# Hybrid decoder layer on eight cores: the gate third of the modulation as row sums on VectorE, and a reshaped end

## Chip, cores, metric

One Trainium2 chip, one program on all 8 cores. The time is the device time of the slowest core in microseconds (us). Three runs of the kernel before gave 373.61, 374.58 and 375.04 us, median 374.58 us.

## What is computed

One inference step of a one-layer mixer over a prompt of 2048 tokens and 8 sample tokens, width 1024. Cut to what matters:

```python
mod = silu(c) @ w_ada + b_ada            # (1024) @ (1024 x 3072); one c for the prompt, one per sample
shift, scale, gate = split(mod, 3)
h = rmsnorm(x) * norm_g * (1 + scale) + shift
z = h @ w_in                             # v (512 columns) and 26 tiles of 128 columns
y = concat(pool(z), dilated_attn(z), conv(z), window_attn(z)) * silu(gate_paths)   # 1152 wide
x = x + gate * (y @ w_out)
out = rmsnorm(x) * final_g
```

The change touches how `gate` is computed (for the prompt and for the core's sample token), when the rows of `w_out` are scaled with it, and how the last residual and the last norm are cut.

## The kernel before, in words

Every core owns 256 prompt tokens and one sample token, and computes keys and values of all tokens that its tokens look at, so no core waits for another. Products of the big matrices are made in three fp32r passes (high times high, high times low, low times high), lines L708 to L710: ScalarE casts a high part (`raw_high`, L1096), VectorE subtracts it for the low part (`raw_low`, L1365). Each engine has its own list of instructions, in the order of the loops in its block, and runs it strictly in that order; semaphores join them.

The stages:

1. Start. SyncE loads `w_ada` in 12 pieces of 1 MB (`ada_load`), `x` in 11 tiles of rows, and `w_v`. TensorE multiplies the pieces of `w_ada` with silu(c) (`strips`, L722): the shift and scale thirds are strips 0 to 3, the gate third is strips 4 and 5. `part` adds each gate strip to `mod`, `spread` (L740) broadcasts the prompt's gate over the partitions with a matmul, ScalarE's `gate_chunk` copies it to `gate_bc`, and `sample_row` (L745) with two copies on VectorE fills `gate_s`, the sample's gate on one partition.
2. Values. For each of 11 row tiles TensorE transposes x (L755) and multiplies with `w_v` (`values`); the results go through `v_dram` and are read back later in the layouts that attention wants.
3. Projections. 26 weight tiles t in the order of `PROJ`: dk0 dq0 dk1 dq1 dk2 dq2 sk0 sq0 sq1 pu0 pg0 pu1 ... For each tile TensorE runs one to four groups of 24 matmuls (8 blocks of rows in three passes) into the banks 0 and 1 in turn. Group n may start only when group n-2 has been emptied (`emptied(pe, n - 2)`). VectorE's program of a tile is: `raw_low` of the tile two ahead, then `shift_column` (the bias column `zb`, L1414 or L1416), then its evacuations; ScalarE's evacuations wait for `zb`. The read-back of the values (13 DMAs, `v_load`, L649) is issued by GpSimd when tile 4 (dk2, the last dilated key tile) is done; they land in the memory that held the activations of the keys. GpSimd then adds a bias to the window values (`svt`, L670, L672) when all 13 have landed.
4. Slots. 10 pairs of attention heads (6 dilated, 4 window) in slots 1 to 10. In the same slots each of the nine 128-row blocks of `w_out` is loaded, multiplied with `gate_bc` on VectorE (`scale_out`, L1375), cast on ScalarE, and split on VectorE (`raw_low`, two slots later). `scale_slot` says which slot scales block k: 1, 2, 2, 3, 4, 5, 6, 7, 8.
5. End. `out_part(b, n, k0, k1)` multiplies token block b with column half n of `w_out`. The sample's row is gathered onto one partition by `sample_out` (L990) and finished there on one partition; the last token half (b=1, n=1) is 27 matmuls 512 wide, then residual (L1723), squares (L1254), root (L1259), reciprocal and one multiplication of 1024 columns (L1718), then the store.

SyncE's queue of loads runs strictly in order: `raw_load(r)` waits until the buffer's earlier tile has been split, so a late `raw_low` also delays the loads.

## Time and profile before

| what | value |
|---|---|
| median of three runs | 374.58 us |
| time of the profiled execution | 373.17 us |
| its span (slowest core, core 4) | 371.4 us |
| spans of cores 0 to 7 | 364.2, 370.9, 362.5, 366.4, 371.4, 363.9, 369.3, 367.0 us |
| busy TensorE / VectorE / ScalarE / GpSimd | 90% / 46% / 38% / 9% of the span |
| mean granted TensorE clock of core 4 | 0.970 |

The span runs from the first to the last instruction of a core; the time of an execution holds 1.8 us more than the longest span. The profile's page shows core 4. "Idle before" a row is the time for which that engine stood still ahead of it, with what released it. A granted clock of 1.00 is 2.4 GHz, 0.50 is 1.2 GHz.

### The profile page before, as it was taken

How to read it: one execution, taken by the hardware profiler on the slowest of the kernel's cores; microseconds unless marked ns; L12 is line 12 of the kernel's file. 1: busy time of each engine (PE TensorE's matmuls, PEld its weight loads, DVE VectorE, ACT ScalarE, POOL GpSimd, SP SyncE). 2: the span in 40 equal slices, each digit the busy share in tenths (PEclk: the TensorE clock that was granted, in tenths of full speed). 3: DMA queues.
4: the chain of work that ended last, by engine and by line, in shares of the span. 5: the costliest groups of instructions: out<-in, count | busy, mean ns of one | idle time of the engine just before them, and what ended most of it. 6: DMA issues, size and time to landing. Idle time of an engine off the chain costs nothing.

```text
span 371.4 us, 6060 instructions; the slowest of 8 cores (362.5 to 371.4 us)
## 1 busy us (share of the span) xinstructions
PE 333.4 (90%) x2505; PEld 278.7 (75%) x2505; DVE 171.5 (46%) x318; ACT 141.2 (38%) x249; POOL 32.8 (9%) x47
## 2 busy tenths in 40 slices
PE   0576799999999999997999997998999999879992
PEld 0236689777669799997999897967877778657682
DVE  1036737445231131401345744446347788892352
ACT  1217534334131041312334326213436777882231
POOL 0004110010010020008006000010000000200000
PEclk9996899999999999999899998998999999999999
DMA  7999971587731051007995992310301323520002
GB/s 163 287 324 354 307 275 46 165 296 252 277 101 57 2 205 58 0 2 230 302 345 178 67 227 96 115 59 2 112 3 58 116 63 111 178 94 2 2 0 113
DMA packets 18276, 52.40 MB, mean 141 GB/s; under 512 B 2719, under 2 KB 3032, under 8 KB 18120
## 3 DMA queue, kind: packets, MB, share of 16 engines
q1 hardware_dynamic: 15448, 43.35, 36.4%
q0 software_dynamic: 2800, 8.65, 9.0%
q8 instruction: 20, 0.33, 0.4%
q14 instruction: 8, 0.07, 0.1%
HBM read 47.45 MB, written 4.57 MB: 140 GB/s over the span
## 4 chain that ended last, share of the span: by engine, by line
PE 80%; DVE 5%; ACT 5%; DMA 5%; issue 3%; SPq 1%; ACTq 0%; DVEq 0%
PE psum L708 19%; PE psum L709 18%; PE psum L710 18%; PE psum L856 5%; PE psum L913 5%; PE psum L870 4%; DMA x_in<-x_rows 3%; PE psum L722 3%; PE psum L755 2%; DMA w_raw<-w_tiles 1%; PE psum L926 1%; DVE w_lo L1365 1%; DVE x_in L1323 1%; PE psum L882 1%; ACT gate_bc L1056 1%
## 5 line engine op out<-in xcount | busy, mean ns | idle before, releaser
L708 PE MATMUL psum<-h_hi_b,w_hi 128*128 128x260 f32 (+3 forms) x288 | 87.3, 303 | 4.2 <-ACT q L1137 2.3
L709 PE MATMUL psum<-h_lo_b,w_hi 128*128 128x260 f32 (+3 forms) x288 | 86.3, 300 | 0.0
L710 PE MATMUL psum<-h_hi_b,w_lo 128*128 128x260 f32 (+3 forms) x288 | 86.0, 299 | 0.0
L708 PEld LDWEIGHTS psum<-h_hi_b,w_hi 128*128 128x128 f32 x288 | 56.1, 195 | 6.3 <-ACT q L1137 2.5
L709 PEld LDWEIGHTS psum<-h_lo_b,w_hi 128*128 128x128 f32 x288 | 56.2, 195 | 0.0
L710 PEld LDWEIGHTS psum<-h_hi_b,w_lo 128*128 128x128 f32 x288 | 56.2, 195 | 0.0
L1365 DVE TENSOR_TENSOR w_lo<-w_raw,w_hi 128x1024 fp32r<-128x1024 f32 x26 | 32.2, 1242 | 42.1 <-ACT w_hi L1096 32.3
L1096 ACT CAST w_hi<-w_raw 128x1024 fp32r<-128x1024 f32 x26 | 27.1, 1047 | 28.3 <-PE psum L710 16.8
L722 PE MATMUL psum<-ada,c_silu 128*32 128x512 f32 x96 | 15.2, 752 | 10.4 <-DMA ada<-w_ada 10.4
L708 PE MATMUL psum<-wv_hi,h_hi_a 128*128 128x384 f32 x40 | 15.6, 389 | 6.5 <-DVE h_lo_a L1343 5.9
L1183 ACT ACTIVATE lg<-lg,stats 128x1024 f32<-128x1024 f32 (+1 forms) x20 | 19.1, 954 | 4.6 <-DVE stats L1533 4.6
L708 PE MATMUL psum<-wv_hi,h_hi_b 128*128 128x512 f32 (+1 forms) x48 | 20.1, 419 | 0.0
L709 PE MATMUL psum<-wv_lo,h_hi_b 128*128 128x512 f32 (+1 forms) x48 | 18.9, 395 | 0.0
L710 PE MATMUL psum<-wv_hi,h_lo_b 128*128 128x512 f32 (+1 forms) x48 | 18.9, 393 | 0.0
L870 PE MATMUL psum<-consts,lg 128*128 128x128 f32 (+1 forms) x128 | 18.3, 281 | 0.4 <-ACT p_t L1196 0.4
L1198 ACT COPY p_t<-psum 128x1024 f32<-128x1024 f32 x12 | 12.1, 1010 | 13.7 <-PE psum L870 13.7
L1533 DVE CUSTOM_DVE_ANT_0 lg<-psum,consts 128x1024 f32<-128x1024 f32 x12 | 14.2, 1223 | 5.0 <-PE psum L856 5.0
L1056 ACT ACTIVATE gate_bc<-x_in 128x1024 f32<-128x1024 f32 (+1 forms) x11 | 11.6, 1056 | 12.6 <-DMA x_in<-x_rows 12.6
L856 PE MATMUL psum<-kd,q 64*32 64x128 f32 (+4 forms) x216 | 15.2, 364 | 1.0 <-DVE stats L1533 1.0
L870 PEld LDWEIGHTS psum<-consts,lg 128*128 128x128 f32 (+1 forms) x128 | 13.4, 139 | 3.2 <-issue 2.8
L1139 ACT ACTIVATE kd<-psum,zb 128x320 f32<-128x320 f32 (+2 forms) x7 | 3.5, 503 | 31.3 <-PE psum L710 29.9
L722 PEld LDWEIGHTS psum<-ada,c_silu 128*32 128x32 f32 x96 | 2.7, 122 | 16.8 <-issue 12.6
(242 smaller groups left out, 591.3 us busy)
## 6 DMA issues: line engine op xcount, KB each, us to landing
w_raw<-w_tiles SPq DMA_DIRECT2D x26, 512.0 KB, 7.0
ada<-w_ada SPq DMA_DIRECT2D x12, 1024.0 KB, 10.2
x_in<-x_rows SPq DMA_DIRECT2D x10, 512.0 KB, 11.8
w_raw<-w_out SPq DMA_DIRECT2D x9, 512.0 KB, 3.4
consts<-const SPq DMA_DIRECT2D x1, 1947.0 KB, 12.4
v<-v_dram POOLq DMA_DIRECT2D x4, 384.0 KB, 11.3
v<-v_dram POOLq DMA_DIRECT2D x1, 1536.0 KB, 21.7
v_dram<-v_stage POOLq DMA_DIRECT2D x5, 256.0 KB, 3.5
```

The costliest lines, as they stand in the source:

```text
L708: pe.matmul(out, hi, mhi, start=start, stop=False)
L709: pe.matmul(out, hi, mlo, start=False, stop=False)
L710: return pe.matmul(out, lo, mhi, start=False, stop=stop)
L722: m = pe.matmul(psum[32 * c:32 * c + 32, 7 if j < 4 else 6, :], c_silu[:, 4 * r + c, :], ada[ADA_BUF[n]][:, c, :], start=(r == 0), stop=(r ...
L856: m = pe.matmul(psum[r0:r1, b, at:at + k_.shape[-1]], q_, k_, start=True, stop=True)
L870: m = pe.transpose(psum[0:w, 4 + x // 512, x % 512:x % 512 + P], lg[s % 3][:, x:x + w], ident)
L913: m = pe.matmul(o, v, pt, start=(x == 0), stop=(x == last))
L1056: nc.scalar.activation(junk_x[0:rows, :], x_in[i % 5][0:rows, :], ACT.Square, accum_out=small[0:rows, i:i + 1]).then_inc(sumsq, 1)
L1096: nc.scalar.copy(dst, raw).then_inc(raw_hi, 1)
L1183: nc.scalar.activation(lg[s % 3][:, 0:u.width], lg[s % 3][:, 0:u.width], ACT.Exp, scale=-1.0, bias=stats[:, c:c + 1], accum_out=stats[:, c ...
L1365: dve.tensor_tensor(dst, raw, hi.bitcast(F32), ALU.subtract).then_inc(raw_split, 1)
L1533: dve.tensor_tensor_reduce(out=lg[s % 3][:, 0:u.width], in0=src, in1=u.off, scale=u.slope, scalar=neg_sink[:, u.head:u.head + 1] if u.swa ...
```

## The change

Strips 4 and 5, `part`, `spread`, `gate_chunk` and `sample_row` are gone. The gate third of `w_ada` is loaded in four pieces of 1 MB into buffers that are free during the key tiles (`gate_load`), and VectorE forms, piece by piece, the sum over the eight 128-row blocks of block times silu(c), for the sample (`sum_s`) and for the prompt (`sum_p`): 32 instructions of 128x512 (`gate_sum`), eight each in tiles 0, 2, 4 and 6. What is left is a sum over the 128 partitions: `spread_gate`, two matmuls 512 wide with ones for the prompt and four of 256 columns for the sample, in tile 8. `gate_complete` adds the bias from preloaded rows. The bias of the window values moves from GpSimd to VectorE in tile 8 (`window_values`), the bias of the own values to VectorE in slot 8 (`own_values`). The loads of the sample's cache move on GpSimd's queue from tile 0 to behind the stores of the keys. The blocks of `w_out` are scaled in slots 1, 1, 2, 2, 3, 4, 5, 5, 6. The sample's row stays on four groups of 32 partitions, 256 columns each, and `sample_out` becomes one small matmul. The last token half is cut into two quarters of 256 columns.

```diff
         def scale_slot(k):
-            return 1 + k if k < 2 else k
+            return (1, 1, 2, 2, 3, 4, 5, 5, 6)[k]
...
-        ADA_ORDER = (2, 3, 0, 1, 4, 5)
+        ADA_ORDER = (2, 3, 0, 1)
+        W_GATE_BUF = (0, 1, 2, 0)
...
+            def gate_load(g):
+                if g == 0:
+                    sp.wait_ge(h_ready, 9)
+                if g == 1:
+                    sp.wait_ge(group_done, 11)
+                if g == 2:
+                    sp.wait_ge(vb_mm, 1)
+                    for b in range(2):
+                        sp.wait_ge(v_stored[b], v_stores(11 + (11 + b) % 2))
+                if g == 3:
+                    sp.wait_ge(gate_summed, 8)
+                sp.dma_start(w_gate[W_GATE_BUF[g]][:], wv[:, 4 * (g % 2):4 * (g % 2) + 4, 512 * (4 + g // 2):512 * (5 + g // 2)]
+                             ).then_inc(w_gate_loaded[W_GATE_BUF[g]], 16)
...
             for r in range(6, RAWS):
+                if r in (6, 8, 10):
+                    gate_load(r // 2 - 2)
+                if r == 11:
+                    gate_bias_load()
                 raw_load(r)
...
+            def spread_gate():
+                one = consts[:, C_ONE:C_ONE + 1]
+                for x in range(2):
+                    pe.wait_ge(gate_summed, 16 * x + 16)
+                    pe.matmul(bank(7 - x), one.broadcast_to([P, P]), sum_p[:, half(x)], start=True, stop=True).then_inc(bc_done, 1)
+                for c in range(4):
+                    m = pe.matmul(psum[32 * c:32 * c + 32, 5, 0:256], one.broadcast_to([P, 32]),
+                                  sum_s[:, 256 * c:256 * c + 256], start=True, stop=True)
+                m.then_inc(bc_done, 1)
...
             for t in range(NT):
                 project(t)
                 if t == 0:
                     spread_shift()
-                    for j in range(4, 6):
-                        sample_row(j)
+                if t == GATE_AT_TILE:
+                    spread_gate()
...
-                out_part(1, 1, 0, Y)
+                out_part(1, 1, 0, Y, 0, 256)
+                pe.wait_ge(res_ready, 2)
+                out_part(1, 1, 0, Y, 256, 512)
...
+            def gate_sum(g, c):
+                if c == 0:
+                    gate_tile_ready(dve, g)
+                x = half(g // 2)
+                for n, total in enumerate((sum_s, sum_p)):
+                    first = g % 2 == 0 and c == 0
+                    done = 8 * g + 2 * c + n
+                    w, scale = w_gate[W_GATE_BUF[g]][:, c, :], c_silu[:, 4 * (g % 2) + c, n:n + 1]
+                    if first:
+                        ins = dve.tensor_scalar(total[:, x], w, scale, None, ALU.mult)
+                    else:
+                        dve.wait_ge(gate_summed, done - 1)
+                        ins = dve.scalar_tensor_tensor(total[:, x], w, scale, total[:, x], ALU.mult, ALU.add)
+                    ins.then_inc(gate_summed, 1)
+
+            def gate_complete():
+                for x in range(2):
+                    dve.wait_ge(bc_done, x + 1)
+                    if x == 0:
+                        dve.wait_ge(gate_bias_loaded, 32)
+                    dve.tensor_tensor(gate_bc[:, half(x)], gate_bc[:, half(x)], bank(7 - x), ALU.add)
+                dve.wait_ge(bc_done, 3)
+                link(dve.tensor_tensor(gate_s[:], gate_s[:], psum[:, 5, 0:256], ALU.add))
+
+            GATE_TILES = (0, 0, 0, 0, 2, 2, 2, 2, 4, 4, 4, 4, 6, 6, 6, 6)
...
+            def window_values():
+                dve.wait_ge(v_loaded, 16 * 13)
+                dve.tensor_tensor(svt[:, 0:5, :], svt[:, 0:5, :], vb[:, 384:512].unsqueeze(1).broadcast_to([P, 5, P]),
+                                  ALU.add).then_inc(v_shifted, 1)
+                dve.tensor_tensor(svt[0:64, 5, :], svt[0:64, 5, :], vb[0:64, 384:512], ALU.add).then_inc(v_shifted, 1)
...
                 for n in of_tile[t]:
                     if not by_act(n):
                         evac(n)
+                        for g, c in steps[:2] if n != of_tile[t][-1] and t else ():
+                            gate_sum(g, c)
+                        steps = steps[2:] if n != of_tile[t][-1] and t else steps
                 if t == 0:
                     dve.wait_ge(vb_mm, 1)
...
                 if t == 0:
                     raw_low(4 + 2)
+                if t == last_tile("sq"):
+                    window_values()
+                for g, c in steps:
+                    gate_sum(g, c)
+                if t == GATE_AT_TILE:
+                    gate_complete()
```

`GATE_AT_TILE` is tile 8 (sq1). At the end ScalarE now takes the root of the last squares with the sum of the others as its bias, and it and VectorE each scale one half of the last 128 rows.

## Rows read from the trace of the kernel before

**Rows 1.** Chain that ended last, core 4: start us, length us, engine, output, line

```profile
90.90 0.91 PE psum L740 x2
...
98.25 1.85 PE psum L722 x16
...
105.83 0.86 PE psum L740 x2
...
128.62 1.82 PE psum L745 x4
...
346.33 1.82 PE psum L990 x8
```

**Rows 2.** Timeline of TensorE, first matmuls of tile 1 and of tile 2's two first groups

```profile
130.36 0.39 PE L708 MATMUL psum<-h_hi_b,w_hi 128*128 128x260 f32 x1
...
133.34 0.32 PE L708 MATMUL psum<-h_hi_b,w_hi 128*128 128x354 f32 x1
...
137.24 0.33 PE L708 MATMUL psum<-h_hi_b,w_hi 128*128 128x354 f32 x1
```

**Rows 3.** Timelines of VectorE and ScalarE in tile 1

```profile
131.60 2.36 DVE L1365 TENSOR_TENSOR w_lo<-w_raw,w_hi 128x1024 fp32r<-128x1024 f32 x2 [0.46 <-ACT w_hi L1096]
133.88 0.15 DVE L1414 TENSOR_TENSOR zb<-psum,consts 128x1 f32<-128x1 f32 x1
...
134.13 0.81 ACT L1139 ACTIVATE q<-psum,zb,consts 128x256 f32<-128x256 f32 x1 [1.60 <-DVE zb L1414]
```

**Rows 4.** Timeline of VectorE in the convolution

```profile
245.99 0.48 DVE L1479 SCALAR_TENSOR_TENSOR y_t<-z_c,conv_w,y_t 128x256 f32<-128x256 f32 x1
246.39 0.21 DVE L1480 SCALAR_TENSOR_TENSOR y_t<-state_z,conv_w,y_t 128x1 f32<-128x1 f32 x1
```

**Rows 5.** Timeline of GpSimd, reading the values back

```profile
167.03 4.79 POOL L649 DMA_DIRECT2D v<-v_dram  x7 [34.16 <-PE psum L710]
...
197.71 1.57 POOL L670 TENSOR_TENSOR svt<-svt,vb 128x640 f32<-128x640 f32 x1 [22.45 <-DMA dec_vn<-v_dram]
```

**Rows 6.** Timeline of VectorE in tiles 6 and 8

```profile
181.09 0.59 DVE L1452 TENSOR_SCALAR sk<-psum,zb 128x354 f32<-128x354 f32 x1 [3.03 <-PE psum L710]
...
187.05 0.15 DVE L1414 TENSOR_TENSOR zb<-psum,consts 128x1 f32<-128x1 f32 x1
```

**Rows 7.** TensorE's wait in tile 6; then stretch, length, granted clock, DMA share, GB/s

```profile
175.47 0.66 PE L708 MATMUL psum<-h_hi_b,w_hi 128*128 128x354 f32 x1 [2.25 <-ACT q L1137]
...
176.00:178.00 2.00, 0.50 0.97 366
```

**Rows 8.** DMA queues from 160 to 200 us: packets, MB, share of 16 engines

```profile
q1 hardware_dynamic: 1440, 5.24, 37.9%
q0 software_dynamic: 1136, 3.71, 32.3%
```

**Rows 9.** The later of the rows 5 on core 6

```profile
200.92 1.57 POOL L670 TENSOR_TENSOR svt<-svt,vb 128x640 f32<-128x640 f32 x1 [24.70 <-DMA dec_vn<-v_dram]
```

**Rows 10.** Slots 7 to 9: timelines of VectorE and TensorE; engines' busy time 322 to 328

```profile
320.87 1.69 DVE L1578 SCALAR_TENSOR_TENSOR y_t<-gates,vb_small,y_t 128x128 f32<-128x128 f32 x1
...
325.13 1.24 PE L913 MATMUL psum<-p_t,svt 128*64 128x128 f32 x16 [1.40 <-ACT p_t L1196]
...
330.47 1.24 PE L913 MATMUL psum<-p_t,svt 128*64 128x128 f32 x16 [0.96 <-DVE gate_r L1564]
...
322.00:328.00 6.00, 4.54 (x52) 2.94 (x50) 5.97 (x13) 4.03 (x12) 1.05 (x2) 1.00 0.82 317
```

In the last of these rows the columns are the stretch, its length, the busy time of TensorE, of its weight loads, of VectorE, ScalarE and GpSimd, the granted clock, the DMA share and GB/s.

**Rows 11.** Chain that ended last, its end

```profile
364.86 0.70 DVE resid L1723
365.58 0.73 ACT junk_o L1254 x2
366.53 0.30 ACT small L1259
367.05 1.28 DVE resid L1718
```

More of the change, by code:

```diff
@@ L983, in out_part, with sample_squares @@
                     m.then_inc(out_mm, 1)
-            def sample_out():
-                pe.wait_ge(row_parts, 1)
-                pe.wait_ge(pt_copied, NU)
-                for c in range(4):
-                    m = pe.matmul(psum[0:1, 4 + c // 2, 256 * (c % 2):256 * (c % 2) + 256], ident[:, 32 * c:32 * c + 1],
-                                  s_part[:], start=True, stop=True)
-                m.then_inc(ys_mm, 1)
+            def sample_squares():
+                pe.wait_ge(sq_done, 1)
+                pe.matmul(psum[:, 7, 256:257], consts[:, C_ONE:C_ONE + 1].broadcast_to([P, P]), small[:, 40:41],
+                          start=True, stop=True).then_inc(sample_sum, 1)
             def slot(j):
@@ L1268, in _ @@
-            root(1, P, 36)
-            for n in range(2):
-                square_half(4 + n, P, resid[:, 1, half(n)], 34 + n)
-            root(2, P, 37)
+            act.wait_ge(res_ready, 1)
+            nc.scalar.activation(junk_o[:, 0:256], r_s[:], ACT.Square, accum_out=small[:, 40:41]).then_inc(sq_done, 1)
+            split_high(3)
+            act.wait_ge(sample_sum, 1)
+            nc.scalar.activation(small[:, 44:45], psum[:, 7, 256:257], ACT.Sqrt, scale=1.0 / (32 * D),
+                                 bias=eps).then_inc(fstd_ready, 1)
@@ new lines, in _ @@
+            for n in range(2):
+                square_half(1 + n, P, resid[:, 0, half(n)], 32 + n)
+            root(1, P, 36)
+            square_half(3, P, resid[:, 1, half(0)], 34)
+            square_quarter(4, 0, 35)
+            square_quarter(5, 1, 37)
+            act.wait_ge(sq_done, 6)
+            act.wait_ge(root_bias, 1)
+            nc.scalar.activation(small[:, 39:40], small[:, 37:38], ACT.Sqrt, scale=1.0 / D, bias=small[:, 38:39]).then_inc(
+                fstd_ready, 1)
+            act.wait_ge(y_scaled, 1)
@@ L1667, in _ @@
                 shift_column(t)
+                steps = [(g, c) for g in range(4) for c in range(4) if GATE_TILES[4 * g + c] == t]
                 for n in of_tile[t]:
```

208 lines of the change are left out of this document (100 added, 108 removed).

## The prediction, made before the changed kernel ran

> **What bounds the kernel now.** First the cores: all eight run the same list, core 4 ended last with a granted clock of 0.970, so no core is held back by another and the page of core 4 is the one to read. Then the page's busy times: TensorE is busy in nine tenths of the span, every other engine in less than half. Then the chain of waits: four fifths of it is TensorE, so an instruction taken from TensorE is worth its length, and work on VectorE costs nothing until TensorE has to wait for it. The question for each step is therefore which instruction of TensorE would wait, and for what. Timelines by engine answer it; I read those of tiles 0 to 10 and of slots 6 to 10, the DMA queues around the read-back of the values, and the same places on the other cores.
>
> **The sum is made on core 4's profiled execution,** 373.17 us, which is 1.41 under the median of the runs (374.58).
>
> *1. Taken from TensorE at the front.* Two strips of 1.85 each (one stands in the rows), two spreads of 0.91 and 0.86, the two sample rows 1.82 [rows 1]: 7.29 us. All stand on the chain and TensorE is never idle from tile 0 of the values to tile 1, so all of it counts: -7.3. The 4 MB of `w_ada` are moved, not saved, and no wait on TensorE hung on them.
>
> *2. Eight sums on VectorE in tile 0.* A product-and-sum of 256 columns is followed by the next instruction after 0.40 us [rows 4]; the trace has none of 512 with both inputs in SBUF. With one column per 1.04 ns for the added 256 that makes 0.67 us; bounds are 0.40 (no slower than 256) and 0.80 (twice that). Eight of them are 5.3 us. They stand behind `raw_low` of tile 2 and ahead of `raw_low` and `zb` of tile 1. Tile 1's matmuls began at 130.36, tile 2's at 133.34 and those of its second group at 137.24 [rows 2], so the second group can start 6.9 after tile 1 began. It needs the bank of tile 1, emptied by ScalarE behind `zb`. Before, `zb` came 3.5 after the start of tile 1 and ScalarE took about 1.1 from there [rows 3], in time. Now: the split of tile 2's weights ends at +2.0, the sums at +7.3, the split of tile 3's (half of the 2.36 of [rows 3]) at +8.4, and ScalarE is done at about +9.4. TensorE waits 2.4. In the trace a wait of 2.25 us was followed by a stretch of 2 us at a granted clock of 0.50, the lower of the two levels (1.2 GHz) [rows 7], and the clock was down in part of the stretches beside it: about 1.4 lost. I add it: +3.8. Bounds: 0 (at 0.40 us the sums end 2.2 earlier and the wait is all but gone) and 5.0. The sums of tiles 2 and 4 come four at a time, 2.7 us, behind evacuations of groups that are each as long as the 3.9 of [rows 2] or little less: hidden, 0; without that cover 2.7 each.
>
> *3. Tiles 6 to 10, counted from 167.0, where tile 4 was done and GpSimd began the read-back* [rows 5]. Tile 6's last evacuation began at +14.1 and tile 8's `zb` came at +20.0 [rows 6]. The eight sums of tile 6 all stand behind that evacuation, because its last group is VectorE's. With 5.3 for them, then split, `zb` of tile 7, split, `zb` of tile 8, VectorE reaches `window_values` at about +24.8. TensorE meanwhile ends tile 8 at +20.0, does `spread_gate` (a 512-wide fp32 matmul is 0.86 to 0.91 [rows 1]; the four of 256 run beside each other, 0.45: together 2.2), waits 0.3 for tile 7's bank, and does both groups of tile 9 until +28.5. `window_values` waits for all 13 loads. Before, they had landed at +30.7 (197.71 [rows 5]); GpSimd waited for them 22.5 us and TensorE did not wait for GpSimd. Now VectorE waits in its place, and behind it in the queue are `gate_complete`, the split of tile 11 and the `zb` of tile 9, for which ScalarE's evacuation waits and behind that TensorE's tile 10. That is the wait the change adds. After the landing: two bias additions 1.0, three additions of the gate 1.6, split 1.1, `zb` and evacuation 0.8: 4.5.
> When do the loads land? In 160 to 200 us the values' queue took 32.3% of the DMA engines, 12.9 us worth, the ten weight tiles 37.9%, 15.2 us, 1.5 each [rows 8]. The weight loads wait for splits, and VectorE being late holds back the last three or four of them. If the engines just work off what is there, the values land 4 us sooner, at +26.7; if not, at +30.7. I take +26.7: TensorE restarts at +31.2, a wait of 2.7, plus 1.4 for the clock [rows 7]. With the 2.5 of the spread: +6.6. Bounds: 2.5 (landing before +24, no wait) and 10.6 (landing at +30.7).
> The Trainium skill, "DMA: Bandwidth & Descriptors", Queues, rings and completion order, says that each DMA engine takes turns between the queues that have work, a packet at a time. By that rule a weight load that isn't issued gives its turns to the values, which is the landing at +26.7; a values' queue held by its own pace would give +30.7 and 4 us more. The trace shows both queues filling the engines together and does not part the two cases.
> The sample's cache loads, now behind the keys' stores, are issued when the stores are, some 3 us behind the landing, at about +30; the decode logits, five tiles on, need them not before +45: 0. (If their cover went, it would show as a wait of TensorE in tile 13.)
>
> *4. Slots.* From 322 to 328 VectorE is busy for 5.97 of 6 us and TensorE for 4.54; TensorE's waits are 1.40, in which VectorE and ScalarE were both late, and 0.96 for VectorE [rows 10]. The new slots of `w_out` take two scalings and two splits (1.14 each) from slots 7 to 9, and GpSimd's addition in slot 7 moves away, beside which a VectorE instruction of usually 0.46 took 1.69 [rows 10]; `own_values` adds 0.9 in slot 8. ScalarE's part of the 1.40 stays. Slots 3 to 5 get three such instructions each; slot 4 had three and ended in time, but the one behind slot 5 may hold TensorE for 0.6. -1.8; bounds -2.8 (both waits and two short ones behind them) and 0.
>
> *5. Sample row.* `sample_out` 1.82 goes [rows 1]; a wait of 0.35 for `gate_r`, which it covered, comes up, and the one-column matmul is 0.2: -1.2; bounds -1.5 and -0.5. The sample's other work was beside TensorE.
>
> *6. The very end.* From the last matmul the chain was 3.5 us: residual 0.70, squares 0.73, root 0.30, last product 1.28, and joins [rows 11]. With a quarter in place of a half: residual 0.42, squares 0.5, root 0.3, reciprocal 0.16, half of the product on each of two engines 0.6, joins 0.2: 2.2. But 54 matmuls of 256 columns at 0.124 (2.98 over 24 [rows 2]) are 6.7, where 27 of 512 took 6.3 (the end of the chain, a matmul every 0.23). -0.9; bounds -1.3 and 0.
>
> Sum: -7.3 + 3.8 + 6.6 - 1.8 - 1.2 - 0.9 = -0.8. Profiled 372.4; on the median's scale 373.8. Core 6 must be looked at too: its GpSimd waited 24.7 us for the values [rows 9], 2.25 more than core 4's, so they land at +33.0 there and its new wait is 2.3 longer; its span is 2.1 shorter. It comes out level.
>
> **Forecast: no measurable change, 373.8 us.** What the front gives is paid back by two new waits on VectorE.
>
> **Rivals.**
> *A, values land in time.* If weight loads are held back earlier than I count, landing comes at +24 or sooner, step 3 costs 2.5 in place of 6.6: 369.7. For it: two queues with 28 us of work between them in some 30 us leave the engines hardly idle [rows 8], so every load that is late helps. Against: 12.9 of values and the six weight tiles that are sure to be issued by then, 1.5 each, are 22 us, and they start at +1.5 [rows 8].
> *B, sums of tile 0 hidden.* If a sum takes 0.4 to 0.5, step 2 is near 0: 370.0, and A and B together 366. Against: one result per cycle in every two-input instruction of the trace [rows 3, 4].
> *C, slower: the values land as before.* Mechanism: `window_values` at the head of VectorE's queue with `zb` of tile 9 behind it. At +30.7 TensorE waits 4 us more: 377.8; on core 6's landing at +33.0 up to 380. Each microsecond of landing later than +24 costs one; the case decides for slower from about +29.5. For it: GpSimd's wait was 22.5 us on core 4 and 24.7 on core 6 [rows 5, 9]. Against: held weight loads.
> *D, the change does not relieve TensorE:* it has 1.3 us of broadcast left in place of 7.3, that is plain in the code, so only the slot part could fail: 375.6, inside the forecast's own range.
>
> **Chances.** Forecast with its own range 371 to 376: 0.38. A: 0.18. B: 0.12, both: 0.04. C: 0.28. A measurement of this kernel tells about 0.5%, 1.9 us, from no change. From these: faster 0.35, same 0.36, slower 0.29. The range takes B and A at the low end and C with core 4's to nearly core 6's landing at the high end: 368.5 to 379.5.
>
> **What would show it.** Step 1: no L722 after tile 6 of the values, tile 0 of the projections some 5.4 earlier. Step 2: TensorE idle before tile 2's second group, released by ScalarE's q evacuation; the sums' mean near 0.7. Step 3: VectorE idle ahead of the svt addition, released by a DMA; TensorE idle ahead of tile 10, then a stretch at 0.50. If VectorE does not wait there, the forecast is too high. Step 4: the waits of 1.40 and 0.96 shorter. Step 6: 2.2 from the last matmul to the store. It is wrong at large if TensorE waits in a place not named, as for a gate piece of `w_ada` or the sample's cache.

## The result, and the profile after

The changed kernel takes 375.51 us (median of 20 runs, 373.94 to 377.79), the kernel before 373.37 in the runs beside it (20, 371.42 to 375.79): a ratio of 1.0056, 95% interval 1.0036 to 1.0076. It is slower by 2.1 us, where 0.8 us faster was forecast, which would have counted as no change. (In some executions of either kernel one die, or both, ran at a lower granted clock and took some per cent longer; all ratios here are of executions without that.) In the profiled execution the slowest core is core 6, not core 4: spans of cores 0 to 7 are 360.2, 369.8, 368.4, 372.1, 363.2, 369.8, 372.4 and 369.7 us, with mean granted clocks from 0.979 (core 0) down to 0.954 (core 6).

The page of the changed kernel, core 6: its head, TensorE's busy time, and the chain of waits by engine and by line.

```profile
span 372.4 us, 6076 instructions; the slowest of 8 cores (360.2 to 372.4 us)
## 1 busy us (share of the span) xinstructions
PE 326.7 (88%) x2498; PEld 280.2 (75%) x2498; DVE 187.3 (50%) x352; ACT 139.6 (37%) x248; POOL 27.9 (8%) x44
...
PE 68%; DMA 11%; DVE 8%; ACT 5%; issue 4%; SPq 1%; POOL 0%; ACTq 0%; DVEq 0%
PE psum L731 17%; PE psum L732 16%; PE psum L733 16%; DMA dec_vn<-v_dram 6%; DMA w_raw<-w_v 5%; PE psum L872 4%; PE psum L929 4%; PE psum L886 3%; PE psum L774 2%; DVE w_lo L1382 1%; ACT wv_hi L1111 1%; PE psum L743 1%; DMA w_raw<-w_tiles 1%; SPq L553 1%; DVE x_in L1340 1%
```

TensorE is 6.7 us less busy than on core 4 of the kernel before, as intended. But the chain, which was four fifths TensorE, now holds a transfer that it did not hold: `dec_vn<-v_dram`, the last load of the values' read-back, with 6% of the span, some 21 us. That is where to look first. Before, only GpSimd waited for it [rows 5].

Where the time went, stage by stage. In every core's timeline of VectorE the bias column `zb` of each projection tile, the scores of each slot (`lg`, one pair of attention heads) and the residuals are time marks; the table has the differences between their starts, as means over the eight cores.

| stage | before | after | difference |
|---|---|---|---|
| start to `zb` of tile 0 | 114.5 | 108.3 | -6.2 |
| tiles 0 to 4 (`zb` to `zb`) | 39.4 | 40.2 | +0.7 |
| tiles 4 to 6 | 21.0 | 20.0 | -1.0 |
| tiles 6 to 9 | 11.2 | 22.4 | +11.1 |
| tiles 9 to 10 | 5.45 | 6.0 | +0.5 |
| tiles 10 to 25 | 77.2 | 76.4 | -0.9 |
| second scores to last scores | 54.0 | 53.3 | -0.7 |
| last scores to first residual | 26.3 | 24.6 | -1.7 |
| first to last residual | 7.66 | 7.75 | +0.1 |
| last residual to the end (slowest core) | 6.5 | 6.0 | -0.5 |

Before rounding these sum to +1.5 us, against +2.1 between the medians. (From the last residual to the end the means over the cores are 6.6 and 5.8.) One row is out of proportion: tiles 6 to 9.

The changed kernel, core 6, timelines: VectorE in tile 0, then TensorE's first matmul of tile 2's second group; GpSimd's issue of the values' loads; the last `zb` ahead of the values, TensorE's last matmul of tile 9, and what followed the landing.

```profile
122.81 0.48 DVE L1429 TENSOR_SCALAR sum_s<-w_gate,c_silu 128x512 f32<-128x512 f32 x1
123.21 0.48 DVE L1429 TENSOR_SCALAR sum_p<-w_gate,c_silu 128x512 f32<-128x512 f32 x1
123.60 0.74 DVE L1432 SCALAR_TENSOR_TENSOR sum_s<-w_gate,c_silu,sum_s 128x512 f32<-128x512 f32 x1
124.26 0.74 DVE L1432 SCALAR_TENSOR_TENSOR sum_p<-w_gate,c_silu,sum_p 128x512 f32<-128x512 f32 x1
...
127.58 1.21 DVE L1382 TENSOR_TENSOR w_lo<-w_raw,w_hi 128x1024 fp32r<-128x1024 f32 x1
128.72 0.14 DVE L1456 TENSOR_TENSOR zb<-psum,consts 128x1 f32<-128x1 f32 x1
...
129.82 0.44 PE L731 MATMUL psum<-h_hi_b,w_hi 128*128 128x354 f32 x1 [2.08 <-ACT q L1152]
...
159.36 4.81 POOL L684 DMA_DIRECT2D v<-v_dram  x7 [53.28 <-PE psum L733]
...
179.86 0.15 DVE L1456 TENSOR_TENSOR zb<-psum,consts 128x1 f32<-128x1 f32 x1
...
183.77 0.28 PE L733 MATMUL psum<-h_hi_b,w_lo 128*128 128x264 f32 x1
...
188.51 0.82 DVE L1582 TENSOR_TENSOR svt<-svt,vb 128x640 f32<-128x640 f32 x1 [8.49 <-DMA dec_vn<-v_dram]
...
189.45 1.27 DVE L1441 TENSOR_TENSOR gate_bc<-gate_bc,psum 128x512 f32<-128x512 f32 x2
190.65 0.41 DVE L1443 TENSOR_TENSOR gate_s<-gate_s,psum 128x256 f32<-128x256 f32 x1
191.09 1.22 DVE L1382 TENSOR_TENSOR w_lo<-w_raw,w_hi 128x1024 fp32r<-128x1024 f32 x1
192.23 0.15 DVE L1458 COPY zb<-psum 128x1 f32<-128x1 f32 x1
...
192.47 0.48 ACT L1154 ACTIVATE z_u<-psum,zb 128x264 f32<-128x264 f32 x1 [10.71 <-DVE zb L1458]
...
193.15 0.56 PE L731 MATMUL psum<-h_hi_b,w_hi 128*128 128x260 f32 x1 [9.10 <-ACT z_u L1150]
```

The eight sums end at 127.6, the wait in tile 2 is 2.08 us. From 180 VectorE stands still for 8.49 us for the values. TensorE has done all it may by 184.05, and waits 9.10. The bias addition at 188.51 answers [rows 5]: it is the same operation on another engine, with another queue behind it.

TensorE of the same core around its restart (stretch, length, busy time, granted clock, DMA share, GB/s):

```profile
193.00:197.30 4.30, 4.15 (x19) 0.51 1.04 135
197.30:200.00 2.70, 2.70 (x24) 1.00 0.74 79
```

The granted clock was 0.51, close to the lower level (1.2 GHz), for 4.3 us behind the 9.1 us wait; at 1.00 the same work is 2.2 us. The wait cost some 2.1 us more in this way.

In the slots, core 6, timeline of TensorE:

```profile
325.67 0.63 PE L886 MATMUL psum<-consts,lg 128*128 128x128 f32 x4 [0.60 <-ACT p_t L1203]
...
328.57 1.24 PE L929 MATMUL psum<-p_t,svt 128*64 128x128 f32 x16 [0.23 <-issue]
...
333.64 1.24 PE L929 MATMUL psum<-p_t,svt 128*64 128x128 f32 x16 [1.26 <-DVE gate_r L1620]
336.28 0.63 PE L886 MATMUL psum<-consts,lg 128*128 128x128 f32 x4 [0.45 <-ACT p_t L1203]
...
349.28 1.24 PE L929 MATMUL psum<-p_t,svt 128*64 128x128 f32 x16 [0.48 <-DVE gate_r L1620]
```

The rows to set beside [rows 10] are the products with `svt`: the waits of 1.40 and 0.96 ahead of the first two of them are now 0.23 and 1.26. One is all but gone, the other grew, and a wait of 0.60 ahead of the slot before is new. The wait of 0.48 for `gate_r` at 349 is the one that the sample row had covered.

The landing decides on every core. For each core of the changed kernel: the landing (start of the bias addition, counted from GpSimd's first load of the values), the wait in tile 6, and the wait ahead of tile 10, from the timelines.

| core | 0 | 1 | 2 | 3 | 4 | 5 | 6 | 7 |
|---|---|---|---|---|---|---|---|---|
| landing | 23.5 | 28.3 | 28.5 | 29.6 | 25.5 | 27.7 | 29.2 | 29.4 |
| TensorE's wait in tile 6 | 0 | 1.52 | 0 | 1.54 | 0.45 | 1.45 | 0 | 1.42 |
| wait ahead of tile 10 | 3.20 | 6.63 | 7.59 | 7.38 | 4.92 | 6.06 | 9.10 | 7.85 |
| landing minus wait | 20.3 | 21.7 | 20.9 | 22.2 | 20.6 | 21.6 | 20.1 | 21.6 |

The last line is nearly constant: 20.1 to 20.9 where tile 6 had no wait or a short one, 21.6 to 22.2 where it had one of 1.5. So the wait is the landing less what TensorE can do until then, and each microsecond of landing costs one.

### The profile page after: what moved, and what is told of

Its sections match the earlier page's. It is cut to its first block, busy times and chain, and to the rows that moved or that the text cites. A ratio compares the mean times of both kernels' runs of the same rounds, so it can differ in the third digit from the quotient of the medians.

```text
span 372.4 us, 6076 instructions; the slowest of 8 cores (360.2 to 372.4 us)
## 1 busy us (share of the span) xinstructions
PE 326.7 (88%) x2498; PEld 280.2 (75%) x2498; DVE 187.3 (50%) x352; ACT 139.6 (37%) x248; POOL 27.9 (8%) x44
## 3 DMA queue, kind: packets, MB, share of 16 engines
q1 hardware_dynamic: 15988, 44.26, 38.5%
## 4 chain that ended last, share of the span: by engine, by line
PE 68%; DMA 11%; DVE 8%; ACT 5%; issue 4%; SPq 1%; POOL 0%; ACTq 0%; DVEq 0%
PE psum L731 17%; PE psum L732 16%; PE psum L733 16%; DMA dec_vn<-v_dram 6%; DMA w_raw<-w_v 5%; PE psum L872 4%; PE psum L929 4%; PE psum L886 3%; PE psum L774 2%; DVE w_lo L1382 1%; ACT wv_hi L1111 1%; PE psum L743 1%; DMA w_raw<-w_tiles 1%; SPq L553 1%; DVE x_in L1340 1%
## 5 line engine op out<-in xcount | busy, mean ns | idle before, releaser
L731 PE MATMUL psum<-h_hi_b,w_hi 128*128 128x260 f32 (+3 forms) x288 | 88.4, 307 | 13.0 <-ACT z_u L1150 9.1
L731 PEld LDWEIGHTS psum<-h_hi_b,w_hi 128*128 128x128 f32 x288 | 57.1, 198 | 15.4 <-DVE w_lo L1382 9.3
L732 PEld LDWEIGHTS psum<-h_lo_b,w_hi 128*128 128x128 f32 x288 | 57.1, 198 | 0.3 <-issue 0.2
L733 PEld LDWEIGHTS psum<-h_hi_b,w_lo 128*128 128x128 f32 x288 | 57.1, 198 | 0.0
L743 PE MATMUL psum<-ada,c_silu 128*32 128x512 f32 x64 | 10.3, 757 | 10.4 <-DMA ada<-w_ada 10.4
L731 PE MATMUL psum<-wo_hi,y_hi 128*128 128x512 f32 (+1 forms) x45 | 16.0, 356 | 0.0
L1458 DVE COPY zb<-psum 128x1 f32<-128x1 f32 x21 | 3.3, 155 | 24.9 <-PE psum L733 24.8
L733 PE MATMUL psum<-wo_hi,y_lo 128*128 128x512 f32 (+1 forms) x45 | 15.7, 349 | 0.0
```

The source lines that it names most:

```text
L731: pe.matmul(out, hi, mhi, start=start, stop=False)
L732: pe.matmul(out, hi, mlo, start=False, stop=False)
L733: return pe.matmul(out, lo, mhi, start=False, stop=stop)
L743: m = pe.matmul(psum[32 * c:32 * c + 32, 7, :], c_silu[:, 4 * r + c, :], ada[ADA_BUF[n]][:, c, :], start=(r == 0), stop=(r == 1))
```

## The experiments

All ratios are to the kernel before, run on the same chip, with 95% intervals. The diffs are cut to the lines that matter. "The changed kernel" is the one above, at 1.0056.

### The added wait alone, in the kernel before

```diff
             # GpSimd, behind the values' loads
-            pool.wait_ge(v_loaded, 16 * 13)
-            nc.gpsimd.tensor_tensor(svt[:, 0:5, :], ...)
             # VectorE, tile 8
+                if t == last_tile("sq"):
+                    dve.wait_ge(v_loaded, 16 * 13)
+                    dve.tensor_tensor(svt[:, 0:5, :], ...)
```

> The kernel before, with one edit: the bias of the window values is added on VectorE in tile 8, behind all 13 loads of the values, instead of on GpSimd. No gate sums and no spread there. My theory (the wait moved onto VectorE's queue is the price): the loads land 28 to 33 us after tile 4's end, VectorE gets to the addition at +20 (or +16 on a core without a wait in tile 6), TensorE ends tile 9 at +26 (or +22.5), and it can restart about 3 us after the landing; held weight loads bring the landing some 4 us forward. TensorE waits 3 to 8 us ahead of tile 10, and the time is 1 to 2% over the kernel before: 377 to 381. Rival (the gate sums and the spread in tiles 6 to 8 are the price, and the addition merely stands beside them): no wait of more than 1 us ahead of tile 10, time within 0.5% of before.

Measured: 1.0251 (1.0184 to 1.0319). Timelines of VectorE and TensorE, core 6:

```profile
189.71 0.82 DVE L1679 TENSOR_TENSOR svt<-svt,vb 128x640 f32<-128x640 f32 x1 [10.21 <-DMA dec_vn<-v_dram]
...
192.70 0.56 PE L703 MATMUL psum<-h_hi_b,w_hi 128*128 128x260 f32 x1 [7.69 <-ACT z_u L1130]
```

The same two rows as in the changed kernel, without one line of the gate's reform. Tiles 6 to 9 take 19.6 to 22.8 us where they took 11.2. Moving the bias addition of the window's values from GpSimd to VectorE costs 9 us by itself; by difference, the rest of the change gains 7. The mechanism is the expected one, the size is above the expected range: waits of 5.5 to 9.9 us ahead of tile 10, where 3 to 8 were expected, and 2.5%, where it was 1 to 2.

### The addition taken out of tile 8, with the sample's loads ahead

```diff
             v_load(dec_vn[:], v_dram[SAMPLE0:SAMPLE0 + 3, :])
+            pool.wait_ge(bc_done, 3)
+            # the sample's four cache loads; no longer behind the stores of keys and values
...
-                if t == last_tile("sq"):
+                if t == 12:
                     window_values()
```

> The changed kernel, with the window values' bias added on VectorE in tile 12 instead of tile 8, and the sample's cache loads issued right behind the values' loads. All else as changed. My theory: the wait ahead of tile 10 (4.9 to 9.1 us on the slow cores, mean 11 us longer from tile 6's to tile 9's bias column) goes but for the spread's 2.2 and the gate addition, so 5 to 8 us come back: ratio 0.978 to 0.990 to the kernel before, 366 to 370 on its scale. Rival (the values' landing is not the cause, VectorE's own work is, sums and gate addition): the wait stays above 4 us and the ratio at 1.00 or over. A third: with TensorE faster, weight loads and values collide more and the wait turns up in tiles 11 to 13; then the ratio is 0.99 to 1.00 and the trace shows it there.

Measured: 0.9758 (0.9694 to 0.9822), some 11 us under the changed kernel, where 5 to 8 were expected to come back. No core waits ahead of tile 10; tiles 6 to 9 take 15.5 us on each of them, tile 9 to 10 4.1. From tile 6 to tile 10 that is 8.8 us less on the mean; the rest was not traced to a place.

### The window's values loaded first

```diff
+            # the five loads of the window's values ahead of the dilated ones, with a semaphore of their own
+            win_load(svt[:, 0:3, :], ...)
...
-                dve.wait_ge(v_loaded, 16 * 13)
+                dve.wait_ge(win_loaded, 16 * 5)
```

> The changed kernel, with the five loads of the window values issued first of the 13 and counted by a semaphore of their own, which is all that VectorE waits for in tile 8. Same instructions on VectorE at the same place. My theory: they land within 8 to 15 us of tile 4's end, VectorE arrives at +24 and does not wait, TensorE's wait ahead of tile 10 is under 2 us; ratio 0.978 to 0.990. This tells the landing from VectorE's work: by the rival (work of sums, window addition and gate addition in tiles 6 to 8) the wait stays above 4 us, ratio 1.00 or over.

(The first attention slot and the sample's second cache load then wait for the other eight loads.)

Measured: 0.9834 (0.9704 to 0.9964). Timeline of TensorE, core 2:

```profile
188.39 0.36 PE L736 MATMUL psum<-h_hi_b,w_hi 128*128 128x260 f32 x1 [0.49 <-ACT z_u L1155]
...
206.78 2.10 PE L957 MATMUL psum<-dec_kv,dq_z 128*6 128x384 f32 x6 [0.62 <-DMA pool_w<-pool_w]
```

VectorE still has the addition in tile 8, but no longer waits for the loads of the dilated values, which it doesn't need, and the wait ahead of tile 10 is down to 0.5. Behind it a second wait shows that no other profile had shown so far, for the sample's cache loads: 0.62 us here, 0.5 to 2.97 on seven of the eight cores (2.97 on core 0).

### The addition given back to GpSimd

The changed kernel with the two additions on GpSimd, as before, behind the sample's cache loads, which are here issued ahead of the stores too.

```diff
+            pool.wait_ge(v_loaded, 16 * 13)
+            nc.gpsimd.tensor_tensor(svt[:, 0:5, :], ...)
...
-                if t == last_tile("sq"):
-                    window_values()
```

> The changed kernel with the window values' bias added on GpSimd again, as in the kernel before, behind the sample's cache loads; the rest of the change stays. Theory (the loss is only that VectorE, which TensorE needs in every tile, stands behind the values' load): no wait ahead of tile 10 for VectorE or ScalarE, tiles 6 to 9 at 15 to 16 us; ratio to before 0.974 to 0.982, equal to the kernel that adds it late on VectorE within its interval. Rival (the values' arrival holds something else too, such as GpSimd's later multiplications, and adding in GpSimd's order brings a wait there): ratio 0.984 to 0.995, with a wait for POOL somewhere between tiles 10 and 20.

Measured: 0.9805 (0.9753 to 0.9858). Tiles 6 to 9 take 15.5 us on seven cores and 17.0 on one. GpSimd waits for the landing again and no engine waits for GpSimd. Two things differ from the changed kernel, the additions and the place of the cache loads. The pair with one difference is this kernel and the one below with the cache loads alone moved, 1.0065: the same work in the same kernel, only the queue in which the wait stands is another, and it is worth 2.6%.

### One tile later, and nothing else

```diff
-                if t == last_tile("sq"):
+                if t == last_tile("sq") + 1:
                     window_values()
```

> The changed kernel with one edit: the window values' bias is added behind tile 9's evacuations on VectorE, not behind tile 8's; the sums' completion stays in tile 8. Theory (the wait is the gap between the time TensorE runs out of what VectorE has released and the values' landing plus what stands behind it): TensorE gets one tile further (5.1 us), and behind the landing stand only the two additions of bias, a split and a bias column, 3.1 us in place of 4.6. On core 6, whose profile in the changed kernel shows the values at 188.5 and would show TensorE through with tile 10 at 189.0, the wait of 9.1 us ahead of tile 10 becomes one of about 2.6 ahead of tile 11; on cores whose wait was under 6.5 it is gone. Ratio to before 0.985 to 0.993. Rival (the values' landing holds TensorE by another way, and VectorE's place in line is not what counts): wait of 5 us or more on the latest core, ratio 1.000 to 1.007.

Measured: 1.0053 (1.0008 to 1.0098). The expected 0.985 to 0.993 did not come: the time is the changed kernel's. Core 4, timelines of TensorE and GpSimd:

```profile
195.44 0.39 PE L731 MATMUL psum<-h_hi_b,w_hi 128*128 128x264 f32 x1 [0.98 <-ACT gates L1152]
...
196.47 0.84 POOL L714 DMA_DIRECT2D pool_w<-pool_w  x1
...
217.19 1.44 PE L952 MATMUL psum<-dec_kv,dq_z 128*6 128x384 f32 x2 [9.72 <-DMA pool_w<-pool_w]
```

The local part of the theory held: core 6, foreseen at 2.6 us ahead of tile 11, had 3.2, other cores 0 to 3.7. But 20 us on, TensorE waits up to 9.72 us for the sample's cache. Those loads stand on GpSimd's queue behind the stores of keys and values, and the first of the stores waits for the additions that moved. In the changed kernel they were issued just as late (`pool_w` at 193.71 on core 6, 34.3 us behind the first load of the values; here 34.4), and the long wait ahead of tile 10 had hidden that: TensorE came late too. They were also slow: `pool_w` landed 9.6 to 20.6 us after its issue on the seven cores whose trace has the landing (3.9 to 5.3 in the kernel before, where it is issued in tile 0), and the five cores with 15.9 and more are the five that waited. The rival's time came out, and not by its mechanism. So there were two limits, one behind the other, both hung on the same landing.

### The two limits taken apart

The sample's cache loads moved ahead of the stores, alone:

> The changed kernel with the sample's four cache loads moved on GpSimd's queue from behind the keys' and values' stores to right behind the window values' loads; the bias of the window values stays on VectorE in tile 8. Theory (two limits lie one behind the other: the window values' landing ahead of tile 10, and some 20 us later the cache loads, which wait for the same landing by way of the stores; in the changed kernel the first is the longer and covers the second): nothing gained here, waits of 3 to 9 us ahead of tile 10 as in the changed kernel, none for a DMA in tile 13; ratio to before 1.003 to 1.009. Rival (the cache loads' late issue alone costs the changed kernel its time, and the wait ahead of tile 10 is given back later): ratio under 0.995.

Measured: 1.0065 (1.0025 to 1.0104), no wait for the cache on any core, and the wait ahead of tile 10 as before. Core 1 shows the latest landing of all profiles, 33.3 us, and the longest wait with it (timelines of VectorE and TensorE):

```profile
194.99 0.83 DVE L1582 TENSOR_TENSOR svt<-svt,vb 128x640 f32<-128x640 f32 x1 [11.22 <-DMA dec_vn<-v_dram]
...
199.64 0.56 PE L731 MATMUL psum<-h_hi_b,w_hi 128*128 128x260 f32 x1 [11.81 <-ACT z_u L1150]
```

Landing minus wait is 20.2 to 20.7 on four cores of this kernel and 21.5 to 21.8 on the four that waited 1.4 to 1.6 in tile 6, so the table above repeats itself with landings from 25.0 to 33.3.

Both edits:

> Both edits: the window values' bias on VectorE behind tile 9, and the sample's cache loads right behind the window values' loads. Theory (either edit alone gains nothing, as each leaves one of two limits; moving the bias alone was measured at 1.0053): waits ahead of tile 11 of 0 to 3.7 us as with the first edit alone, none for a DMA in tile 13, where that kernel had up to 9.7; ratio to before 0.982 to 0.990. Rival (with the bias late the wait in tile 13 is for the DMA engines' throughput and not for the loads' place in line: earlier issue then slows the weights and the values instead): ratio 0.995 to 1.005, values landing later than 29 us behind tile 4.

Measured: 0.9895 (0.9860 to 0.9931). The theory's 0.982 to 0.990 holds it. Core 3, where the wait ahead of tile 11 was longest:

```profile
196.03 0.59 PE L731 MATMUL psum<-h_hi_b,w_hi 128*128 128x264 f32 x1 [2.65 <-ACT gates L1152]
```

| | cache loads behind the stores | cache loads ahead of them |
|---|---|---|
| addition in tile 8 | 1.0056 | 1.0065 |
| addition in tile 9 | 1.0053 | 0.9895 |
| addition in tile 12 | not run | 0.9758 |
| addition on GpSimd | not run | 0.9805 |

Either edit alone does nothing, both together gain 1.6%. With the loads ahead of the stores `pool_w` still took 9.9 to 14.7 us to land, and no core waited for it: its place in line was what mattered, not the speed of the transfer.

### The wait in tile 2

```diff
-            GATE_TILES = (0, 0, 0, 0, 2, ...
+            GATE_TILES = (1, 1, 1, 1, 2, ...
```

> The changed kernel, with the first eight sums run behind tile 1's bias column instead of ahead of it (in tile 1 in place of tile 0). My theory: TensorE's wait of 2.08 us in tile 2 goes on every core, bias column of tile 1 comes 5 us sooner, and what follows is 2.1 us earlier on each core; but what comes 2.1 us earlier at tile 4's end gives the values' loads a 2.1 us earlier start too, so it is kept in full: ratio to before 1.0056 - 0.0056 = 1.000. Rival (the landing of the values is set by the memory's rate from a fixed point and not by tile 4's end): the 2.1 us go into a longer wait ahead of tile 10, ratio stays 1.005.

Measured: 0.9991 (0.9964 to 1.0019). The time is as expected, the trace isn't. Core 2, timelines of ScalarE and TensorE:

```profile
130.75 1.05 ACT L1111 CAST w_hi<-w_raw 128x1024 fp32r<-128x1024 f32 x1 [5.38 <-DMA w_raw<-w_tiles]
...
134.03 0.42 PE L731 MATMUL psum<-h_hi_a,w_hi 128*128 128x320 f32 x1 [2.05 <-ACT kd L1154]
```

The wait of 2.08 is gone and one of 0.81 to 2.05 has come some 4 us later. ScalarE waits 5.38 us for tile 4's weights, which stand on SyncE's queue behind a piece of 1 MB of the gate's matrix; the change put it there. Tiles 0 to 4 took 38.7 to 40.0 us, only 0.8 less than before this edit on the mean. The piece was issued at 121.33 and tile 4's weights at 123.26, and they took 7.5 us to land. So tile 2 had two limits as well: VectorE's sums, and hidden behind them a queue of loads.

With that piece moved behind tile 4's weights too:

```diff
-                if r in (6, 8, 10):
-                    gate_load(r // 2 - 2)
+                if r in (6, 9, 10):
+                    gate_load(r // 2 - 2 if r != 9 else 2)
```

> The changed kernel with the first eight gate sums behind tile 1's bias column, and on SyncE's queue the gate matrix's third piece (1 MB) behind tile 4's weights and not ahead of them. Theory (the wait in tile 2 is a queue's: first VectorE's, behind the eight sums, and with the sums moved SyncE's, as tile 4's weights lie behind 1 MB of gate matrix): both are gone, TensorE waits under 0.5 us in tiles 1 to 3 on every core, tiles 0 to 4 take 37.5 to 38.3 us and not 40.0; the window's values arrive at the same distance behind tile 4, so the wait ahead of tile 10 stays; ratio to before 1.000 (0.996 to 1.002), about 2 us below the changed kernel. Rival 1 (what costs tiles 1 to 3 their time is VectorE's total work there, not its order): tiles 0 to 4 stay at 39 to 40 us, ratio 1.003 to 1.006. Rival 2 (the gain is handed on whole: TensorE comes sooner to the wait ahead of tile 10, because the values' trip starts at a GpSimd write that does not move with tile 4): tiles 0 to 4 short, tiles 6 to 9 longer by as much, ratio 1.004 to 1.006.

Measured: 0.9944 (0.9900 to 0.9987). Waits in tiles 1 to 3 are 0.64 us and less, tiles 0 to 4 take 37.6 to 38.5 us, 2.1 less than in the changed kernel on the mean. Tiles 6 to 9 are what they were (22.3), so the gain is not handed to the later wait, as rival 2 had it. The ratio lies under the expected range, 1.1% under the changed kernel's, which is more than the 2 us of the trace; the two intervals also allow 0.5%.

### Slots

```diff
         def scale_slot(k):
-            return 1 + k if k < 2 else k
+            return (1, 1, 2, 2, 3, 4, 5, 5, 6)[k]
```

> The kernel before with one line of the change: the scaling of W_out's pieces spread over the slots by the new table. Theory (the slots' gain in the changed kernel, 0.7 us from the second scores to the last, comes from this table alone): ratio 0.996 to 0.9985, the waits of 1.40 and 0.95 us for ScalarE in the slots smaller, and about 0.7 us less between second and last scores. Rival (the gain comes from what else left the slots, the gate row's work of the sample and its three small operations): ratio 0.999 to 1.001 and the slots as long as before.

Measured: 1.0001 (0.9943 to 1.0059), an interval too wide for an effect of 1 us. The trace tells it, since these two stages agree within a few hundredths on nearly all cores. Timeline of TensorE, core 4:

```profile
321.07 1.24 PE L913 MATMUL psum<-p_t,svt 128*64 128x128 f32 x16 [1.40 <-ACT p_t L1196]
...
325.27 1.24 PE L913 MATMUL psum<-p_t,svt 128*64 128x128 f32 x16 [0.39 <-DVE gate_r L1564]
...
327.92 0.63 PE L870 MATMUL psum<-consts,lg 128*128 128x128 f32 x4 [0.45 <-ACT p_t L1196]
```

The wait of 1.40 [rows 10] stands as it was, on all eight cores; the one of 0.96 is down to 0.39, and the new one of 0.60 ahead of both is here too. Second to last scores take 53.7 us (54.02 before, 53.3 in the changed kernel), last scores to first residual 25.66 (26.34, 24.63). So theory and rival each had half of it: the table alone gives 1.0 us of the 2.4 that both stages gained in the change, 0.3 of the 0.7 between the scores. The wait of 1.40 went with something else in the change; the addition that left GpSimd's slot 7 is the candidate that the prediction names, and was not run alone. In the second stage the sample's row, 1.82 [rows 1], leaves.

### All repairs together

The addition in tile 12, cache loads ahead of the stores, first sums behind tile 1, third gate piece behind tile 4's weights:

> All repairs at once: the changed kernel with the window values' bias added in tile 12 and the sample's cache loads ahead of it, the first eight gate sums behind tile 1's bias column, and the gate matrix's third piece behind tile 4's weights on SyncE's queue. Theory (two separate waits, one in tile 2 and one ahead of tile 10): the two gains add, tiles 0 to 4 at 37.5 to 38.3 us and tiles 6 to 9 at 15.5; ratio to before 0.968 to 0.974, some 2 us under the kernel that moves the bias alone (0.976). Rival (GpSimd's chain or the sums of tiles 4 to 6 are next in line at once, so that the second gain is absorbed): ratio 0.974 to 0.978.

Measured: 0.9727 (0.9687 to 0.9767), 363.8 us. Tiles 0 to 4 take 37.6 to 38.4, tiles 6 to 9 15.5. In the trace the gains add; in time the interval overlaps that of the kernel with the late addition alone (0.9758), so the sum isn't shown by it.

The same with the addition on GpSimd:

> The repaired kernel in its second form: first eight gate sums behind tile 1's bias column, gate matrix's third piece behind tile 4's weights on SyncE's queue, and the window values' bias added on GpSimd again (in the first form it is added on VectorE in tile 12). Theory (the first form pays 0.9 us in tiles 10 to 13 for the additions that stand on VectorE in tile 12, 13.3 us there against 12.4 where GpSimd adds them): tiles 10 to 13 at 12.4, the rest as in the first form; ratio to before 0.967 to 0.973, where the first form had 0.9727. Rival (GpSimd's 1.6 us addition comes in the way of VectorE's work in tiles 8 to 10, or delays the stores and with them something late): ratio 0.974 to 0.980 and tiles 6 to 10 longer than 19.6.

Measured: 0.9709 (0.9664 to 0.9755), 363.3 us: the fastest here, 2.9% under the kernel before. Tiles 10 to 13 take 12.2 to 12.5 us on seven of eight cores, where the additions on VectorE made it 13.3; tiles 6 to 10 take 19.6. It is within the interval of the other form.

## Why the prediction was wrong, step by step

**Step 1, front: right.** Foreseen -7.3, 1.8 of them behind tile 0; tile 0's `zb` came 6.2 us earlier on the mean, where 5.5 was expected, and from 60 us to tile 1 TensorE waited nowhere for more than 0.3 us.

**Step 2, sums in tile 0: right in mechanism, its clock term too large, its second cover missed.** The sum of 512 follows after 0.66 us (0.67 taken), the wait was 2.08 on every core (2.4). But the added 1.4 for the clock came on one core of eight: core 7 took 41.5 us for tiles 0 to 4, at a granted clock of 0.57 in the first 4 us behind the wait; the others took 40.0, at 1.00. With the sample row's 1.8 taken out, the step cost 2.6 us and not 3.8. That the first two sums are quicker (0.40) was not in the estimate: they have one tensor as input, the others two. The Trainium skill, "VectorE: DVE Perf Modes", Mode 2×_2P, says that an instruction with one tensor as input, in SBUF, can use both read ports and give two results per cycle, and one with two tensors can't; with 0.40 against 0.66 for 512 columns the trace agrees. What the step did not see is that tile 4's weights stood behind a gate piece on SyncE's queue. In the changed kernel the sums, later still, hid it.

**Step 3, the window's values: the failed step.** Its mechanism came out: VectorE idle ahead of the bias addition, released by a DMA; behind the landing 4.6 us (4.5 foreseen) until TensorE restarts; TensorE idle ahead of tile 10. Its size did not: +10.6 for tiles 4 to 10 on the mean, against +6.6. The term that failed is the time at which TensorE runs dry, taken as 28.5 us after tile 4's end. Measured, it is the last line of the table plus 4.6: 24.7 to 25.5 where tile 6 had no long wait, 26.2 to 26.8 where it had one. Core 6, the slowest: 24.7. The 28.5 came from core 4 of the kernel before and held that core's wait in tile 6, 2.25, and the clock that it lost, 1.4 [rows 7]. Half of the cores of the kernel before had no such wait (cores 0, 2, 5 and 7), and there tile 9's `zb` came at +19.3 to +19.4, on core 4 at +23.1; on none of the cores of the changed kernel is the wait over 1.54. It is a wait for late weights (on core 4 of the kernel before ScalarE stood 5.15 us for them), and it varies from core to core. A microsecond that TensorE waits in tile 6 it doesn't wait ahead of tile 10: 28.5 less 3.65 is 24.9. VectorE's arrival, foreseen at +24.8, held the same wait: it came at +20.7 to +21.2 on the cores without a long wait in tile 6, at +22.2 to +22.3 on the others.

On core 4, on which the sum was made, tiles 4 to 10 grew by 5.8 us, not far from the 6.6. That was luck: readiness came 3.3 us sooner than foreseen and the landing, at +25.5, 1.2 sooner, so the wait was 4.9 and not 2.7, and the wait of 2.25 in tile 6 had shrunk to 0.45.

The second term, the landing, was forecast at +26.7 and is +27.7 on the mean, with 23.5 to 29.6 over the cores; before, it was 28.5 to 33.0, mean 30.4. What counts is the slowest core. For core 6 the prediction took a landing 2.3 later, at +29.0, and called the core level with core 4, as its span had been 2.1 shorter. The landing came at +29.2, as foreseen. The wait was 9.1: 2.7 as on core 4, plus 2.5 for the later landing, plus 3.8 because TensorE was ready sooner, and only the last was not foreseen. Rival C's case, "values land as before", did not occur: every core landed sooner than it had (core 2 by 0.04 us); but the step's price in that case, 10.6, did, through the other term. The expectation that the landing decides from +29.5 on was wrong by the same 3.65: by these numbers it decides for slower from an estimated +26.

Why the values land sooner is not settled. The prediction held that VectorE, being late, keeps weight loads back. Two pairs differ in that alone. In the kernel before, moving the addition to VectorE brought the mean landing from 30.4 to 28.5 us. In the changed kernel with the cache loads ahead of the stores, the addition on VectorE has 29.0 and on GpSimd, where VectorE isn't late, 28.3: the other way round. Each mean is from one execution whose cores differ by 4 to 8 us, and the kernel before with the new slot table, equal to it in this stage, had 31.1. The Trainium skill, "DMA: Bandwidth & Descriptors", Queues, rings and completion order, says that each DMA engine takes turns between the queues that have work. The prediction took the whole 4 us as such an effect. These runs neither show nor exclude an effect of that kind: what they have is below the spread between cores.

**The cover that step 3 priced at 0.** The sample's cache loads, "needed not before +45: 0", with the remark that their loss would show as a wait of TensorE in tile 13. It did not show in the changed kernel, and the price of 0 was right there only because TensorE was 3 to 9 us late: on core 2 `pool_w` landed 1.1 us ahead of its use. With the first limit moved by one tile the wait was up to 9.7 us. The remark was right about the place and the estimate of slack was wrong: the last of the four loads was issued at +28.8 to +34.8 (+30 foreseen), took 10.8 to 19.0 us more to land, and a TensorE that isn't held is there at +42 to +43, not at +45.

**Steps 4 and 5, slots and sample row: -3.0 foreseen, -2.4 measured** (0.7 between the scores, 1.7 behind them). The 1.40, of which ScalarE's part was to stay, shrank to 0.23, and the 0.96 grew to 1.26, where both were to become shorter. New are the 0.60, where 0.6 was feared behind slot 5, and the 0.48 for `gate_r`, where 0.35 was foreseen.

**Step 6, the end: -0.9 foreseen, -0.4 measured.** The 54 narrow matmuls cost nothing to speak of (+0.1 from first to last residual), what lies behind gained 0.5 between the slowest cores (0.8 on the mean), not 1.3.

The sum by measured terms: -6.2 (front) -1.8 (sample row of the front) +2.6 +10.6 -2.4 -0.4, and -0.9 in tiles 10 to 25, which no step named: +1.5. With step 3 at the foreseen 6.6 it would be -2.5: the mis-sized term is larger than the whole difference between the kernels.

## What to carry to other kernels

Before a wait is moved to another engine's queue, write down what stands behind it there. GpSimd had waited 22 us for these loads at no cost; the same wait ahead of VectorE's splits and bias columns cost 9 us, and giving it back, with the cache loads issued earlier, made the change a gain of 2%. When pricing a new wait, take the time at which the waiting engine is ready from the cores that have no other wait ahead of it, and the landing from the core that has the latest: both ends are in the trace, and the slowest core is the one on which they meet. And a repair that gains nothing can be half of a repair: where two limits hang on one event, remove both before judging either.

## What the hardware did that was not expected

- A wait of 2.08 us on TensorE, the same to the hundredth on all cores, is followed by a stretch at the lower clock on some cores and not on others. In the changed kernel core 6 had 1.00 throughout and core 7 0.57 over the 4 us behind it. Seven kernels have this wait; on 18 of their 56 cores the granted clock was 0.57 to 0.64 over the next 4 us and tiles 0 to 4 took 1.5 us longer, on the other 38 it stayed at 1.00. The waits ahead of tile 10 in the five kernels that have them, 3.2 to 11.8 us, were followed by 0.50 on all 40 cores. A clock term behind a wait of 2 us is a chance, not a sum; behind the longer ones here it always came.
- The same 13 loads, issued at the same point of the program, land 23.5 to 33.3 us later, depending on core and execution, 4 to 8 us apart within one execution.
- The clock also fell where no new wait explains it. The changed kernel's TensorE, 205 to 220 us and 250 to 265 us, on core 6 and then on core 5, which has the same waits in tiles 13 to 25 to within 0.02 us:

```profile
205.00:220.00 15.00, 15.00 (x109) 0.82 0.63 138
...
250.00:265.00 15.00, 13.36 (x82) 0.79 0.00 0
```

```profile
205.00:220.00 15.00, 15.00 (x123) 1.00 0.64 130
...
250.00:265.00 15.00, 13.36 (x103) 1.00 0.01 1
```

  Tiles 13 to 25 took 66.4 us on core 6 and 61.95 on core 5. With the longest wait ahead of tile 10 this made core 6 the slowest. In the first stretch TensorE was busy throughout. Cores 2, 3 and 7 show the same level there, 0.81 to 0.83 over 10 to 15 us, cores 0, 1, 4 and 5 show 1.00. What lowered the clock stays open.
